# Early modulation: raw float32 weight tiles as the stationary operand instead of split weights as the moving one

**Profiler page.** The page is one execution under the profiler, slowest core; times in us unless marked ns, Lnnn a source line. Parts: engine busy times, 40 slices in busy tenths (PEclk is TensorE's granted clock), DMA queues, the critical chain, the costliest instruction groups (busy, mean ns, idle before and its releaser), DMA issues.

```text
span 2842.8 us, 51062 instructions
## 1 busy us (share of the span) xinstructions
PE 2625.3 (92%) x19815; PEld 2472.6 (87%) x19815; DVE 1677.4 (59%) x3190; ACT 1038.3 (37%) x2231; POOL 649.3 (23%) x774
## 2 busy tenths in 40 slices
PE   5688888888789899899999999999999999999997
PEld 2267777778678898799999999999999999999997
DVE  5878878777664688754444444444444444444454
ACT  4545555555543544442222222222222222222224
POOL 3766666656431154210000000000000000000003
PEclk9789999999899999899999999999999999999998
DMA  8764454445332355422333332223332223222231
GB/s 288 236 191 152 138 159 148 149 140 150 101 100 68 116 158 168 126 75 75 90 90 90 91 90 86 85 84 90 90 90 84 84 88 90 87 85 84 89 105 66
DMA packets 448981, 325.05 MB, mean 114 GB/s; under 512 B 44394, under 2 KB 425738, under 8 KB 447648
## 3 DMA queue, kind: packets, MB, share of 16 engines
q1 hardware_dynamic: 442800, 302.55, 35.9%
q0 software_dynamic: 5248, 14.63, 1.6%
q10 hardware_dynamic: 688, 4.47, 0.4%
HBM read 307.73 MB, written 14.07 MB: 113 GB/s over the span
## 4 chain that ended last, share of the span: by engine, by line
PE 58%; DVE 4%; DMA 2%; issue 1%; ACT 1%; SPq 0%; ACTq 0%; POOL 0%; DVEq 0%
PE ps L1526 19%; PE ps L1525 19%; PE ps L1524 19%; DVE oT L1226 2%; DMA w_raw<-in_w_out 2%; DVE x L1334 0%; ACT w_hi L791 0%; SPq L499 0%; DVE w_lo L1140 0%; DVE x_lo L1132 0%; ACT x_hi L981 0%; DVE cv L1125 0%; PE ps L1738 0%; DVE n_acc L1102 0%; DVE n_sq L1101 0%
## 5 line engine op out<-in xcount | busy, mean ns | idle before, releaser
L1524 PE MATMUL ps<-x_hi,w_hi 128*128 128x272 f32 x4480 | 1331.9, 297 | 33.4 <-DVE x_lo L1132 11.8
L1526 PE MATMUL ps<-x_hi,w_lo 128*128 128x272 f32 x4480 | 1308.8, 292 | 0.0
L1525 PE MATMUL ps<-x_lo,w_hi 128*128 128x272 f32 x4480 | 1299.5, 290 | 0.0
L1524 PEld LDWEIGHTS ps<-x_hi,w_hi 128*128 128x128 f32 x4480 | 856.9, 191 | 47.7 <-issue 25.6
L1525 PEld LDWEIGHTS ps<-x_lo,w_hi 128*128 128x128 f32 x4480 | 858.3, 192 | 1.7 <-issue 1.7
L1526 PEld LDWEIGHTS ps<-x_hi,w_lo 128*128 128x128 f32 x4480 | 855.1, 191 | 0.0
L1140 DVE TENSOR_TENSOR w_lo<-w_raw,w_hi 128x1024 fp32r<-128x1024 f32 x432 | 526.6, 1248 | 431.0 <-ACT w_hi L791 429.8
L791 ACT ACTIVATE w_hi<-w_raw 128x1024 fp32r<-128x1024 f32 x432 | 441.1, 1056 | 789.4 <-PE ps L1526 545.5
L690 POOL TENSOR_TENSOR oT<-oT 128x256 f32<-128x256 f32 x480 | 383.1, 798 | 362.9 <-ACT oT L850 313.5
L1525 PE MATMUL ps<-y_lo,w_hi 128*128 128x272 f32 x1408 | 407.2, 289 | 0.0
L1524 PE MATMUL ps<-y_hi,w_hi 128*128 128x272 f32 x1408 | 405.8, 288 | 0.0
(11 more groups left out here) (194 smaller groups left out, 1961.8 us busy)
## 6 DMA issues: line engine op xcount, KB each, us to landing
w_raw<-in_w_mod SPq DMA_DIRECT2D x192, 512.0 KB, 4.7
w_raw<-in_w_up SPq DMA_DIRECT2D x176, 512.0 KB, 4.7
w_raw<-in_w_down SPq DMA_DIRECT2D x88, 512.0 KB, 4.5
w_raw<-in_w_in SPq DMA_DIRECT2D x56, 512.0 KB, 4.6
w_raw<-in_w_in SPq DMA_DIRECT2D x32, 256.0 KB, 4.1
w_raw<-in_w_out SPq DMA_DIRECT2D x16, 512.0 KB, 5.4
w_raw<-in_w_out SPq DMA_DIRECT2D x64, 128.0 KB, 3.9
x_transposed<-xT SPq DMA_DIRECT2D x4, 1088.0 KB, 5.7
```

Of the source, the lines that this page charges most:

```text
L1524: pe.matmul(out[:, 0:n], hi_w, hi_x, start=first, stop=False)
L1525: pe.matmul(out[:, 0:n], hi_w, lo_x, start=False, stop=False)
L1526: return pe.matmul(out[:, 0:n], lo_w, hi_x, start=False, stop=last)
```

**Old kernel.**

| what | value |
|---|---|
| median of the runs | 2840.49 us |
| the profiled execution's span (and its time) | 2842.8 us |
| PE busy | 2625.3 us (92%) |
| PEld busy | 2472.6 us (87%) |
| DVE busy | 1677.4 us (59%) |
| ACT busy | 1038.3 us (37%) |
| POOL busy | 649.3 us (23%) |
| DMA | 325.05 MB, mean 114 GB/s |
| share of the chain that ended last | PE 58%, DVE 4%, DMA 2% |

**Computes.**

```python
cs  = silu(c)                                  # c: one row of 2048 for the prompt, one for the sample
mod = cs @ w_mod[li] + b_mod[li]               # 6 * 2048 columns; float32
sh_a, sc_a, gt_a, sh_f, sc_f, gt_f = split(mod, 6)
h   = rmsnorm(x, g_attn[li]) * (1.0 + sc_a) + sh_a
z   = h @ w_in[li]                             # first of the large products
```

**Modification.** The 64 early chunks are no longer split. Each 128 x 128 piece of a raw tile is loaded as the stationary operand, and `cs` (128 x 2) moves; the sums land as columns in PSUM, and the copies of rows and the matmuls with `pair` go. Early chunks no longer wait for VectorE, but for the DMA alone, and a raw buffer is free when TensorE has used it. The scale is folded into the normalisation on VectorE, and the shift into the split on ScalarE and VectorE; GpSimd has no part in it any more. The first two tiles of `w_in` move ahead to place 50 of the stream.

```diff
-STREAM = [("e", _e) for _e in range(EC)] + [("w", 0), ("w", 1)]
+STREAM = [("e", _e) for _e in range(W_AT)] + [("w", 0), ("w", 1)] + [("e", _e) for _e in range(W_AT, EC)]
@@ SyncE
-                if old[0] != "mod":
-                    sp.wait_ge(s_lo, old[1] + 1 + (EC if old[0] == "w" else 0))
+                if old[0] == "w":
+                    sp.wait_ge(s_lo, old[1] + 1)
+                elif old[0] == "e":
+                    sp.wait_ge(m_used, old[1] + 1)
@@ GpSimd
-            for kt in range(KT):
...
-                pool.tensor_tensor(n0_sq[kt % 2][:, :], xT[:, kt, :], xT[:, kt, :], ALU.mult).then_inc(sq_mul, 1)
...
-            for kt in range(KT):
-                pool.tensor_tensor(xT[:, kt, :], xT[:, kt, :], n0_rstd[:, :], ALU.mult).then_inc(n_mul, 1)
-                if kt < 2 * EGT:
-                    scale_shift(kt)
...
@@ ScalarE
-            for e in range(EC):
-                if e >= NW:
-                    act.wait_ge(m_used, e - NW + 1)
-                hi(e, e % NR, LOADED[("e", e)])
...
+            for kt in range(KT):
+                act.wait_ge(xt_t, kt + 1)
...
+                act.activation(n0_sq[kt % 2][:, :], b, ACT.Square).then_inc(sq_mul, 1)
+                act.activation(xT[:, kt, :], b, ACT.Copy).then_inc(xt_ev, 1)
...
+            for kt in range(3 * EGT):
+                h_hi(kt)
+            hi_early(0)
+            hi_early(1)
+            for kt in range(3 * EGT, KT):
+                h_hi(kt)
@@ VectorE
-            for e in range(EC):
-                lo(e, e % NR, e)
...
+            def h_mul(kt):
+
+                for a, c, g in ((0, TP, 0), (TP, TS, 1)):
+                    ins = dve.scalar_tensor_tensor(out=xT[:, kt, a:a + c], in0=xT[:, kt, a:a + c],
+                                                   scalar=mod[:, SC_A + kt, g:g + 1], in1=n0_rstd[:, a:a + c],
+                                                   op0=ALU.mult, op1=ALU.mult)
+                ins.then_inc(n_mul, 1)
...
+            for q in range(4):
+                if q == 3:
+                    lo(0, RAW_OF[("w", 0)] % NR, 0)
+                    lo(1, RAW_OF[("w", 1)] % NR, 1)
+                for g in range(max(3, 2 * q), 2 * q + 2):
+                    group_mod(g)
+                dve.wait_ge(mod_ok, q + 1)
+                for kt in range(EGT * q, EGT * q + EGT):
+                    h_mul(kt)
+                    if kt >= 2:
+                        h_lo(kt - 2)
+            h_lo(KT - 2)
+            h_lo(KT - 1)
@@ TensorE
-                pe.wait_ge(s_lo, e + 1)
+                raw = RAW_OF[("e", e)] % NR
+                pe.wait_ge(ld_raw[raw], LOADED[("e", e)])
                 for k in range(EK):
                     kt = EK * (e % EPG) + k
-                    for part in (w_hi, w_lo):
-                        mm = pe.matmul(bank(7 - g % 2)[0:4, :], c_parts[:, kt, :], part[e % NW][:, EG * k:EG * k + EG],
-                                       start=(kt == 0 and part is w_hi), stop=(kt == KT - 1 and part is w_lo))
+                    for t in range(EGT):
+                        w = EG * k + P * t
+                        mm = pe.matmul(bank(7 - g % 2)[:, 2 * t:2 * t + 2], w_raw[raw][:, w:w + P], cs[:, kt, :],
+                                       start=(kt == 0 and t == 0), stop=(kt == KT - 1 and t == EGT - 1),
+                                       skip_group_check=True)
                 mm.then_inc(m_used, 1)
```

More of the change, by code:

```diff
@@ L222 @@
 X_AT = 8
-SUM_AT = X_AT + KT + 2
-LAG = NW
-NORM_AT = {34 + 2 * k if k < 8 else 57 + 2 * (k - 8): k for k in range(12)}
+SUM_AT = X_AT + KT + 4
+W_AT = 50
 LATE1 = 24 * LPG
@@ L278 @@
 FC0 = ZH + OH
-SC0 = EC + FC0
+SC0 = FC0
 assert len(STREAM) % NR == FC0 % NR == EC % NR == 0
@@ L326, in build @@
         lam = [on(st0, f"lambda{i}", [P, A_DK]) for i in range(4)]
-        c_parts = on(st0, "c_parts", [P, KT, 4], F32R)
-        mod_rows = [on(st0, f"mod_rows{i}", [P, EG]) for i in range(2)]
-        pair = on(st0, "pair", [P, 2])
         rows = on(st0, "rows", [P, 9, P])
@@ L404, in build @@
         ld_x, ld_rows, ld_small, scratch_out = sem("ld_x"), sem("ld_rows"), sem("ld_small"), sem("scratch_out")
-        ld_c, c_hi, c_lo = sem("ld_c"), sem("c_hi"), sem("c_lo")
-        e_ev, e_t, e_tev = sem("e_ev"), sem("e_t"), sem("e_tev")
+        ld_c, e_tev = sem("ld_c"), sem("e_tev")
         sq_mul, sq_add = sem("sq_mul"), sem("sq_add")
@@ L556, in _ @@
             pool.memset(minus_half, -0.5).then_inc(consts, 1)
-            pool.wait_ge(consts, 4)
-            pool.tensor_tensor(pair[0:4, :], ident[0:4, 0:2], ident[0:4, 2:4], ALU.add).then_inc(consts, 1)
             tiled = lambda a: a.rearrange("(k p) -> k p", p=P)
@@ L573, in _ @@
                 pool.dma_start(lam[i][:, :], bc(A[f"lambda_{x}"])).then_inc(ld_small, 16)
-            for kt in range(KT):
-                pool.wait_ge(xt_ev, kt + 1)
-                if kt >= 2:
-                    pool.wait_ge(sq_add, max(1, kt - 2))
-                pool.tensor_tensor(n0_sq[kt % 2][:, :], xT[:, kt, :], xT[:, kt, :], ALU.mult).then_inc(sq_mul, 1)
[L580 to L589, removed]
-            for kt in range(KT):
-                pool.tensor_tensor(xT[:, kt, :], xT[:, kt, :], n0_rstd[:, :], ALU.mult).then_inc(n_mul, 1)
-                if kt < 2 * EGT:
-                    scale_shift(kt)
-            for kt in range(2 * EGT, 3 * EGT):
-                scale_shift(kt)
             def natural(ki, item):
@@ L778, in _ @@
                            cols[:, CT, 0:2 * KT].rearrange("p (g k) -> p g k", g=2), ACT.Silu).then_inc(cs_ok, 1)
-            act.wait_ge(cs_ok, 1)
-            act.activation(c_parts[:, :, 0:2], cs[:, :, :], ACT.Copy).then_inc(c_hi, 1)
-            act.wait_ge(consts, 5)
+            act.wait_ge(consts, 4)
             def root(n, dst):
@@ L795, in hi_early, with h_hi @@
                     act.wait_ge(g_done, 2 * ((c - NW) // 2) + 2)
-                else:
-                    act.wait_ge(m_used, EC - NW + c + 1)
                 hi(c, RAW_OF[("w", c)] % NR, LOADED[("w", c)])
[L800 to L807, removed]
+            def h_hi(kt):
@@ L809, in scale_shift @@
                 act.wait_ge(n_mul, kt + 1)
-                act.wait_ge(mod_ok, kt // EGT + 1)
                 for a, c, g in ((0, TP, 0), (TP, TS, 1)):
[L812 to L821, removed]
@@ L823, in _ @@
-            for e in range(EC):
-                if e >= NW:
-                    act.wait_ge(m_used, e - NW + 1)
-                hi(e, e % NR, LOADED[("e", e)])
[L827 to L833, removed]
+                    ins = act.activation(x_hi[:, kt, a:a + c], xT[:, kt, a:a + c], ACT.Identity,
+                                         bias=mod[:, SH_A + kt, g:g + 1])
@@ L834, in _ @@
+                ins.then_inc(n_hi, 1)
+            for kt in range(KT):
+                act.wait_ge(xt_t, kt + 1)
+                b = bank(2 * (kt % 2), 2)[:, 0:T]
+                if kt >= 2:
+                    act.wait_ge(sq_add, max(1, kt - 2))
+                act.activation(n0_sq[kt % 2][:, :], b, ACT.Square).then_inc(sq_mul, 1)
+                act.activation(xT[:, kt, :], b, ACT.Copy).then_inc(xt_ev, 1)
+                if kt == 0:
                     act.wait_ge(lam_dot, 2)
                     act.activation(tiny[:, 4:6], tiny[:, 6:8], ACT.Exp).then_inc(lam_exp, 1)
-                if e == SUM_AT + LAG:
-                    root(0, n0_rstd[:, :])
@@ L838, in _ @@
-                if e in NORM_AT:
-                    h_hi(NORM_AT[e])
+            root(0, n0_rstd[:, :])
+            for kt in range(3 * EGT):
[4 more added lines that the diff above has]
+                h_hi(kt)
             def late_mul(n):
@@ L863, in softmax_exp @@
                 ins.then_inc(t_exp, 1)
[L865 to L872, removed]
             for k, (hf, part, parts, t, item) in enumerate(SLOTS):
@@ L1091, in _ @@
             row_out(0)
-            dve.wait_ge(c_hi, 1)
-            dve.tensor_tensor(c_parts[:, :, 2:4], cs[:, :, :], c_parts[:, :, 0:2].bitcast(F32), ALU.subtract
-                              ).then_inc(c_lo, 1)
             def add_square(kt, x, sq, acc):
@@ L1146, in group_mod @@
                 t0 = early_tile(g)
-                dve.wait_ge(e_t, g + 1)
+                dve.wait_ge(m_used, EPG * (g + 1))
                 for st in range(2):
-                    ins = dve.tensor_tensor(mod[:, t0:t0 + EGT, st], bank(5)[:, 2 * t0 + st:2 * (t0 + EGT):2],
+                    ins = dve.tensor_tensor(mod[:, t0:t0 + EGT, st], bank(7 - g % 2)[:, st:2 * EGT:2],
                                             cols[:, BT, t0:t0 + EGT], ALU.add)
@@ L1154, in group_mod @@
                     scales(t0, t0 - SC_A, EGT)
+            def h_mul(kt):
[4 more added lines that the diff above has]
+                ins.then_inc(n_mul, 1)
             def h_lo(kt):
                 dve.wait_ge(n_hi, kt + 1)
-                dve.tensor_tensor(x_lo[:, kt, :], xT[:, kt, :], x_hi[:, kt, :].bitcast(F32), ALU.subtract
```

(73 more changed lines are left out.)

**Predicted.** The prediction took TensorE's early matmuls, mostly at 1.2 GHz, to bound the start: 218 us for 64 chunks plus about 30 us for first loads and transposes, a first product some 72 us later, 2912 us in all, range 2810 to 2926.

**Outcome.** The edit cost 2.8% of the run time.

| what | before | after |
|---|---|---|
| median of the runs | 2840.16 us (2834.97 to 2843.26, 4 runs) | 2920.31 us (2917.37 to 2927.44, 4 runs) |
| span of the profiled execution | 2842.8 us | 2925.7 us |
| first product of `w_in` | 174.7 us | 258.5 us |
| span from there to the end | 2668.1 us | 2667.2 us |

The change makes the kernel slower: the ratio to before is 1.0284, 95% interval 1.0263 to 1.0304. The whole difference lies ahead of the first product. It starts 83.8 us later; what follows takes as long as it did (2842.8 - 174.7 = 2668.1 us before, 2925.7 - 258.5 = 2667.2 us after).

A forecast was written before the change was run, and what follows sets the result against it.

The forecast's parts named there:

- the mechanism that it named: Early stage: two moving columns seem to do little to hold the clock, so TensorE runs mostly at 1.2 GHz.
- both clocks: Early chunks on TensorE: 118 us at 2.4 GHz or 218 us at 1.2 GHz.
- The first large product carries the whole difference.: Start of the kernel: the first product starts some 72 us later; work from there on is as before.
- With the split gone the loading and TensorE are left, and TensorE's own work sets the stage.: Before the first product: TensorE's 55.3 us wait for VectorE's split goes; 64 chunks of eight float32 matmuls are added.
- A record of a two-column matmul costs 0.115 us at 2.4 GHz and 0.213 us at 1.2 GHz.: Early matmuls: pace taken from earlier small two-column matmuls; 16 records a chunk make 1.84 us or 3.4 us.
- Two moving columns do little to hold the clock.: Early stage on TensorE: mostly at 1.2 GHz, with the first product near 245 to 250 us.
- The ground for that step: Kernel before: after eight small matmuls at 108.34 us and 1.20 us idle, the next matmul ran at the slow pace.
- The total of 2912 us.: Whole kernel: 2912 us, with the first product some 72 us later; 0.67 for slower by over 0.2%.
- about 30 us on top: Early stage, beside the chunks: about 30 us for the first loads, beside those of x, and for the transposes.
- 218 us for the chunks: Early stage on TensorE: sixty-four chunks of 16 records take 218 us at 1.2 GHz.
- The other side: Early stage: dense weight loads hold 2.4 GHz, first product near 149 us, kernel 2815 us; faster by over 0.2% had 0.29.

**Why the prediction was right.**

The main cause of the measured outcome: the 512 early matmuls move two columns for every weight load of 128, and at that TensorE runs at its lower clock of 1.2 GHz, 0.215 us a record in place of about 0.115 us (each matmul shows as two records in the trace). Its early stage, which the split on VectorE and the loads had bounded before, becomes 221.9 us of TensorE's own work, and the first large product starts at 258.5 us in place of 174.7 us. The forecast of 2912 us was 8.3 us low, by the mechanism that it named; its range of 2810 to 2926 us took in both clocks, so the range alone would have told little.

- *The first large product carries the whole difference.* Right: it moved by 83.8 us, the span of the profiled execution by 82.9 us, and the rest of the kernel takes 2667.2 us against 2668.1 us.
- *With the split gone the loading and TensorE are left, and TensorE's own work sets the stage.* Right: the early matmuls waited 7.1 us for loads in the changed kernel. With three quarters of them left out the kernel took 2808.8 us and the first product came at 140.2 us, then bound by the loads (334 GB/s). That is about what taking the split away would have been worth without a new bound: 34.7 us, against 2843.5 us for the kernel before in the same session.
- *A record of a two-column matmul costs 0.115 us at 2.4 GHz and 0.213 us at 1.2 GHz.* Right: 0.109 us behind a burst of wide matmuls added to the changed kernel, 0.215 us in the stream; 64 chunks took 221.9 us of TensorE against 218 us forecast. The figure came from a weight load on 4 partitions and was used for 128. The Trainium skill, "TensorE: Matmul & The Clock Gate", section "LDWEIGHTS (loading the stationary operand)", has the load's time go by its columns and not by the partitions; the traces agree (with two moving columns at the full clock, 0.115 us a record with 4 partitions before and 0.109 us with 128).
- *Two moving columns do little to hold the clock.* Right, and shown from both sides. With 96 columns in place of 2 and twelve wide matmuls added, the kernel took 2844.6 us, 75.7 us less than the change; with the same twelve matmuls and two columns it took 2940.7 us, and the granted clock fell to 0.50 behind each burst, in the two-column stream, while TensorE had no gap. In its Part 1 the same page of the Trainium skill puts it that "the default state is throttled, and activity releases the throttle". The traces agree in that the changed kernel ran at the slow pace from its first early matmul on, and add that a TensorE with 9.1 us of waits in 250 us, busy with weight loads and two columns each, did not come to the full clock until the first products ran.
- *The ground for that step* was thin, and the row it rested on could not have shown it: slow matmuls after eight small ones, but also after 1.20 us without work. In the same trace, of the kernel before, the pace held right behind the eight small matmuls at 68.95 us, and fell at 76.14 us behind 2.30 us without work, with no two-column matmul since:

```profile
68.95 1.03 PE L1482 MATMUL ps<-pair,mod_rows 4*128 4x2 f32 x8
69.91 0.40 PE L1498 MATMUL ps<-w_hi,c_parts 128*4 128x512 f32 x1
...
73.60 0.24 PE L1514 MATMUL ps<-ident,x_nat 32*128 32x32 f32 x1
76.14 0.59 PE L1498 MATMUL ps<-w_hi,c_parts 128*4 128x512 f32 x1 [2.30 <-DVE w_lo L1140]
```

  Columns and idle time are told apart only by the runs after the change, so that the step held is in part luck.
- *The total of 2912 us.* 8.3 us low. The term that was mis-sized is the "about 30 us on top" of 218 us for the chunks: in the profiled execution, the longest of the four, it came to about 40 us (258.5 less 218). TensorE's first early matmul began at 6.2 us, its later waits were 9.1 us, and the 16 turns of transposes took 1.26 us each at the lower clock (102.01 to 103.27 us), 20 us in all.
- *The other side, a first product at 149 us and 2815 us in all if the weight loads held the full clock.* Not what happened, and it was not tried as such: where 96 moving columns and the twelve added matmuls kept the full clock for most of the stage, the first product came at 168.9 us. The added matmuls are 11.0 us of that (5.59 + 5.42) and the waits for loads 11.5 us; the first four chunks and a stretch near 140 us still ran wholly or partly at the lower clock.

Left open: how few columns would still hold the clock, and what the wide stream takes without the twelve added matmuls, were not tried.

**What to carry to other kernels.**

Before a narrow operand is made the moving one to save work elsewhere, price the weight loads at TensorE's lower clock: a stream of loads with two columns each looks like a busy engine and ran here at half speed for 250 us. If such a stream must be, columns that nobody reads can pay for themselves: 96 in place of 2 cost 0.008 us a record at the same clock (0.117 against 0.109 us), and with them and twelve wide matmuls a record came from 0.215 to 0.117 us. That brought the kernel back to the time of the kernel before (2844.6 against 2843.5 us), not below it. Then look for the instruction that everything waits for (here the first product), and read both traces from there.

**What the runs showed of the hardware that was not expected.**

- At the full clock a record with 96 moving columns takes 0.117 us and one with 2 columns 0.109 us. At the lower clock the two are 0.220 us (23.30 to 26.82 us for 16) and 0.215 us. So 94 more columns add well under a tenth to a record that has a weight load of 128 columns of its own.
- The granted clock reads 1.00 from the start of the trace until the first stretch on record, also where the pace is that of 1.2 GHz: in the changed kernel 1.00 with 142 records in 30 us, up to a first stretch at 263.2 us, and with the twelve wide matmuls added, which put earlier changes on record, 0.50 with the same 142 records. Such a column is to be checked against the spacing of equal instructions.
- The clock also came up without a burst near: after 3.25 us without work the stream of 96 columns went from a granted clock of 0.66 (mean of 140 to 150 us) to 1.00 (150 to 160 us).
